# Four chunks of the second layer's modulation computed on VectorE in the first layer's MLP

**Profile.** The page is one execution under the profiler, slowest core; times in us unless marked ns, Lnnn a source line. Parts: engine busy times, 40 slices in busy tenths (PEclk is TensorE's granted clock), DMA queues, the critical chain, the costliest instruction groups (busy, mean ns, idle before and its releaser), DMA issues.

```text
span 1248.7 us, 20286 instructions
## 1 busy us (share of the span) xinstructions
PE 1235.4 (99%) x8200; PEld 1159.1 (93%) x8200; DVE 790.9 (63%) x1484; ACT 575.1 (46%) x949; POOL 130.2 (10%) x109
## 2 busy tenths in 40 slices
PE   7999999999999999999999999999999999999999
PEld 6977999889989999999989879998899999999998
DVE  5545576548778777773363656764495978777532
ACT  3435565533365444442244446645334655455321
POOL 0212000006400000000014200000092000000000
PEclk9999999999999999999999999999999999999999
DMA  9852233553733444448543312345446234343443
GB/s 371 308 198 87 80 107 123 189 193 105 267 135 123 154 159 161 148 154 285 190 184 136 129 68 95 104 147 178 154 165 240 102 119 135 119 135 119 135 143 127
DMA packets 52685, 195.68 MB, mean 157 GB/s; under 512 B 6320, under 2 KB 6736, under 8 KB 51440
## 3 DMA queue, kind: packets, MB, share of 16 engines
q1 hardware_dynamic: 52272, 193.69, 44.7%
q0 software_dynamic: 320, 0.69, 0.2%
HBM read 192.10 MB, written 2.26 MB: 156 GB/s over the span
## 4 chain that ended last, share of the span: by engine, by line
PE 94%; DVE 2%; DMA 2%; issue 1%; ACT 0%; SPq 0%; DVEq 0%
PE bank L1330 27%; PE bank L1332 26%; PE bank L1331 26%; PE bank L1289 2%; PE bank L1632 1%; PE bank L1612 1%; DMA start_ada<-start_ada 1%; DVE w_lo L912 1%; PE bank L1398 1%; PE bank L1402 1%; PE bank L1602 1%; PE bank L1403 1%; DMA ada<-ada_w 1%; PE bank L1587 1%; PE bank L1387 1%
## 5 line engine op out<-in xcount | busy, mean ns | idle before, releaser
L1330 PE MATMUL bank<-act_hi,w_hi 128*128 128x384 f32 x1368 | 465.9, 341 | 1.1 <-DVE act_lo L956 0.7
L1332 PE MATMUL bank<-act_hi,w_lo 128*128 128x384 f32 x1368 | 457.8, 335 | 0.0
L1331 PE MATMUL bank<-act_lo,w_hi 128*128 128x384 f32 x1336 | 446.8, 334 | 0.0
L912 DVE TENSOR_TENSOR w_lo<-w_raw,w_hi 128x1024 fp32r<-128x1024 f32 x251 | 314.5, 1255 | 188.7 <-ACT w_hi L599 188.2
L599 ACT ACTIVATE w_hi<-w_raw 128x1024 fp32r<-128x1024 f32 x251 | 264.2, 1053 | 160.8 <-DMA w_raw<-stream 160.6
L1330 PEld LDWEIGHTS bank<-act_hi,w_hi 128*128 128x128 f32 x1368 | 257.3, 188 | 13.6 <-issue 9.6
L1332 PEld LDWEIGHTS bank<-act_hi,w_lo 128*128 128x128 f32 x1368 | 256.9, 188 | 0.0
L1331 PEld LDWEIGHTS bank<-act_lo,w_hi 128*128 128x128 f32 x1336 | 251.1, 188 | 0.6
L1330 PE MATMUL bank<-mlp_hi,w_hi 128*128 128x384 f32 x352 | 118.7, 337 | 0.0
L1332 PE MATMUL bank<-mlp_hi,w_lo 128*128 128x384 f32 x352 | 118.3, 336 | 0.0
L1331 PE MATMUL bank<-mlp_lo,w_hi 128*128 128x384 f32 x352 | 118.3, 336 | 0.0
(11 more groups left out here) (235 smaller groups left out, 1530.5 us busy)
## 6 DMA issues: line engine op xcount, KB each, us to landing
w_raw<-stream SPq DMA_DIRECT2D x251, 512.0 KB, 3.3
ada<-ada_w SPq DMA_DIRECT2D x56, 512.0 KB, 4.3
start_ada<-start_ada SPq DMA_DIRECT2D x8, 1024.0 KB, 18.1
ada_norm<-ada_w SPq DMA_DIRECT2D x16, 512.0 KB, 5.6
ada_head_a<-ada_w SPq DMA_DIRECT2D x8, 512.0 KB, 5.4
start_raw<-start_w SPq DMA_DIRECT2D x8, 448.0 KB, 18.7
params<-params SPq DMA_DIRECT2D x2, 926.0 KB, 12.4
x<-x_in SPq DMA_DIRECT2D x2, 768.0 KB, 5.4
```

What stands on the lines that cost most here:

```text
L912: V.tensor_tensor(wlo[s][:, :], raw[s][:, :], whi[s][:, :].bitcast(F32), ALU.subtract).then_inc(lo_ready, 1)
L1330: T.matmul(out, wb[s][0][:, w, :], hi[k], start=first and k == 0, stop=False)
L1331: T.matmul(out, wb[s][0][:, w, :], lo[k], start=False, stop=False)
L1332: ins = T.matmul(out, wb[s][1][:, w, :], hi[k], start=False, stop=last and k == n - 1)
```

**Timings so far.**

| | us |
|---|---|
| timed executions | 1250.24, 1248.73, 1249.48; median 1249.48 |
| span of the profiled execution (its own time is not recorded apart from it) | 1248.7 |
| TensorE products busy | 1235.4 (99%) |
| TensorE weight loads busy | 1159.1 (93%) |
| VectorE busy | 790.9 (63%) |
| ScalarE busy | 575.1 (46%) |
| GpSimd busy | 130.2 (10%) |

**Computes.**

```python
mod = jnp.einsum('bd,de->be', jax.nn.silu(cond), p['w_ada']) + p['b_ada']      # cond: (1, 1024); w_ada: (1024, 6144)
sh1, sc1, g1, sh2, sc2, g2 = jnp.split(mod[:, None, :], 6, axis=-1)
h = _rms(x, p['g_norm1']) * (1 + sc1) + sh1
u = h @ p['w_in']                      # gates and the inputs of four token mixers
...                                    # pooling, differential attention, Fourier, latent attention
x = x + g1 * (merged @ p['w_out'])
h2 = _rms(x, p['g_norm2']) * (1 + sc2) + sh2
x = x + g2 * _conv_ffn(h2, p['w_up'], p['conv_w'], p['conv_b'], p['w_down'])
```

**Change tried.** Chunks 0, 1, 2 and 4 of the second layer are no longer products on TensorE. Their weights are stored by output row (128 output channels by 1024 inputs, 512 KB); VectorE multiplies such a tile by a condition that was spread over all partitions and sums each row in the same instruction, two instructions for each of 32 tiles, in the first layer's MLP. The tiles come through the two ring buffers. The conditions go out to memory and come back spread. Chunk 3 goes to where the eight units ahead of the second layer stood, chunk 5 stays.

```diff
@@ the order of the units, and the new schedule
-ADA_ORDER = ([(0, q, k) for q in range(6) for k in range(KD)]
-             + [(1, 0, k) for k in range(KD)]
-             + [(1, q, k) for q in (1, 2) for k in range(4)]
-             + [(1, q, k) for q in (1, 2) for k in range(4, KD)]
-             + [(1, q, k) for q in range(3, 6) for k in range(KD)])
+ADA_ORDER = [(0, q, k) for q in range(6) for k in range(KD)] + [(1, q, k) for q in (3, 5) for k in range(KD)]
...
-ADA_STEP = ([0] * 12 + [2, 0, 2, 2, 0, 2, 0, 2, 0, 2, 2, 2],) * 2
-ADA_TAIL = (0, 0)
-MOD_STEP = {18: 3}
+ADA_STEP = ([0] * 12 + [2, 0, 2, 2, 0, 2, 0, 2, 0, 2, 2, 2], [0] * STEPS_ALL)
+MOD_STEP = ({18: 3}, {})
+ROW_CHUNKS = (0, 1, 2, 4)
+ROWS = [(q, e) for q in ROW_CHUNKS for e in range(KD)]
+ROW_OPS = 2 * len(ROWS)
+UP_ROWS = [1 + (p % 3 == 2) for p in range(FB)]
+DOWN_ROWS = [1, 1, 2, 1, 2, 2] + [1, 1, 2] * 5 + [2, 2, 2]
+ROWS_AFTER = list(itertools.accumulate(UP_ROWS + DOWN_ROWS))
+HOLE_LOW = 3
@@ SyncE: loads
+            def load_rows(b):
+                if b >= 2:
+                    sp.wait_ge(rows_read, 2 * (b - 1))
+                sp.dma_start(ada[b % 2][:, :], ada_rows[b:b + 1, :, :].rearrange("a p n -> (a p) n")).then_inc(rows_loaded[b % 2], 16)
+
+            def load_rows_behind(o):
+                nonlocal row
+                while row < len(ROWS) and 2 * (row - 1) <= o:
+                    load_rows(row)
+                    row += 1
...
                 if l == 0:
                     sp.wait_ge(unit_done, FROM + SKIP)
+                    with nc.allow_non_contiguous_dma(reason="2048 numbers, once"):
+                        for t in range(2):
+                            sp.dma_start(cond_rows[t, :, :].rearrange("k p -> p k"), conds[:, :, t]).then_inc(spread_stored, 16)
...
                 if l < DEPTH - 1:
-                    load_ada(ring)
-                    load_ada(ring + 1)
-                    ring += 2
+                    sp.wait_ge(ada_done, RING[ring - 1] + 1)
+                    load_rows_behind(0)
+                    sp.wait_ge(spread_stored, 32)
+                    sp.dma_start(spread_t[:, :], cond_rows.rearrange("t k p -> (t k p)").unsqueeze(0).to_broadcast([P, 2 * D])
+                                 ).then_inc(spread_loaded, 16)
+                    sp.dma_start(bias_t[:, :], params[l + 1, :, PCOL["b_ada"][0]:PCOL["b_ada"][1]]).then_inc(spread_loaded, 16)
                 for i in range(U_UP // SLOTS):
                     for j in range(SLOTS):
                         load_unit(P0 + SLOTS + j, i)
-                    if l < DEPTH - 1 and 2 <= i < 2 + KD:
-                        load_ada(ring)
-                        ring += 1
+                    if l < DEPTH - 1 and i >= 1:
+                        load_rows_behind(ROWS_AFTER[2 * i - 1])
...
                         if 2 <= n < 2 + KD:
                             load_hole_ada(n - 2)
-                        if n in (5, 11, 17):
-                            load_ada(ring)
-                            load_ada(ring + 1)
-                            ring += 2
+                        load_rows_behind(ROWS_AFTER[FB - 1 + n])
@@ VectorE: products, bias, and where they stand
+                def row_products(o0, o1):
+                    for o in range(o0, o1):
+                        b, t = o // 2, o % 2
+                        q, e = ROWS[b]
+                        if o == 0:
+                            dve.wait_ge(spread_loaded, 32)
+                        if t == 0:
+                            dve.wait_ge(rows_loaded[b % 2], 16 * (b // 2 + 1))
+                        at = 8 * CHUNK[q] + e
+                        if o > 0:
+                            dve.wait_ge(rows_read, o)
+                        V.scalar_tensor_tensor(prod_t[:, :], ada[b % 2][:, :], 1.0, spread[:, t, :], ALU.mult, ALU.mult,
+                                               accum_out=mod[:, at, t:t + 1]).then_inc(rows_read, 1)
+
+                def row_bias(q):
+                    k0 = 8 * CHUNK[q]
+                    dve.wait_ge(rows_read, 2 * KD * (ROW_CHUNKS.index(q) + 1))
+                    ins = V.tensor_tensor(mod[:, k0:k0 + KD, :], mod[:, k0:k0 + KD, :],
+                                          bias_t[:, k0:k0 + KD].unsqueeze(2).to_broadcast([P, KD, 2]), ALU.add)
...
                             ins.then_inc(norm_full, 1)
-                        if k == 0 and n == 0 and l > 0:
-                            modulation(l, 1)
+                        if k == 1 and n == 0 and l > 0:
+                            dve.wait_ge(ada_done, HOLE_ADA + HOLE_LOW)
...
+                    dve.wait_ge(shift_ready, l)
                     norm(0)
-                    modulation(l, 2)
+                    modulation(l, 3)
...
                         low(glo[:, i * 2 + j, :], f[:, 3, :],
                             ghi[:, i * 2 + j, :]).then_inc(mlp_lo, 1)
+                        if l < DEPTH - 1:
+                            row_products(ROWS_AFTER[i * 2 + j] - UP_ROWS[i * 2 + j], ROWS_AFTER[i * 2 + j])
                 if l < DEPTH - 1:
                     dve.wait_ge(head_par_loaded, 16 * l + 32)
-                    modulation(l + 1, 0)
+                    row_bias(0)
                     scales(sc1, 8, "g1")
...
                         if u + 3 < U_DN:
                             split(D0 + u + 3)
+                        if l < DEPTH - 1:
+                            row_products(ROWS_AFTER[FB + u] - DOWN_ROWS[u], ROWS_AFTER[FB + u])
...
                 if l < DEPTH - 1:
+                    row_bias(1)
+                    row_bias(2)
+                    row_bias(4)
                     split(UNITS + 2)
@@ TensorE: products left out
-                    c = ATTN_ADA[l] + sum(ADA_STEP[l][:i])
-                    ring_ada(c, c + ADA_STEP[l][i])
-                c = ATTN_ADA[l] + sum(ADA_STEP[l])
-                ring_ada(c, c + ADA_TAIL[l])
+                    if l == 0:
+                        c = ATTN_ADA + sum(ADA_STEP[l][:i])
+                        ring_ada(c, c + ADA_STEP[l][i])
...
-                    if l < DEPTH - 1 and i in (1, 3, 5, 7):
-                        ring_ada(UP_ADA + i - 1, UP_ADA + i + 1)
...
-                        at = i * 4 + d
-                        if l < DEPTH - 1 and at in (1, 3, 5, 6):
-                            pair = DOWN_ADA + 2 * (1, 3, 5, 6).index(at)
-                            ring_ada(pair, pair + 2)
```

More of the change, by code:

```diff
@@ L12 @@
+import itertools
 import math
@@ L63 @@
 CHUNK = (1, 0, 2, 3, 4, 5)
-ADA_ORDER = ([(0, q, k) for q in range(6) for k in range(KD)]
-             + [(1, 0, k) for k in range(KD)]
-             + [(1, q, k) for q in (1, 2) for k in range(4)]
-             + [(1, q, k) for q in (1, 2) for k in range(4, KD)]
-             + [(1, q, k) for q in range(3, 6) for k in range(KD)])
+ADA_ORDER = [(0, q, k) for q in range(6) for k in range(KD)] + [(1, q, k) for q in (3, 5) for k in range(KD)]
 ADA_AT = {unit: c for c, unit in enumerate(ADA_ORDER)}
-ATTN_ADA = (HEAD + KD, 72)
+READ_AT = {pair: n for n, pair in enumerate([(0, q) for q in range(6)] + [(1, q) for q in (3, 5)])}
+ATTN_ADA = HEAD + KD
 MIX_ADA = (7, 9, 10, 12)
-NORM_ADA = (40, 88)
-UP_ADA, DOWN_ADA, HOLE_ADA = 48, 56, 64
-RING = [*range(16, 40), *range(48, 64), *range(72, 88)]
-ADA_STEP = ([0] * 12 + [2, 0, 2, 2, 0, 2, 0, 2, 0, 2, 2, 2],) * 2
-ADA_TAIL = (0, 0)
-MOD_STEP = {18: 3}
+NORM_ADA = (40, 56)
+HOLE_ADA = 48
+RING = range(16, 40)
+STEPS_ALL = 24
+ADA_STEP = ([0] * 12 + [2, 0, 2, 2, 0, 2, 0, 2, 0, 2, 2, 2], [0] * STEPS_ALL)
[7 more added lines that the diff above has]
+HOLE_LOW = 3
 STRIP = 32
@@ L134, in mod_bank @@
 def mod_bank(layer, q):
-    return (6, 0) if (layer, q) == (1, 2) else (7, 2 * P * (q % 2))
+    return 7, 2 * P * (q % 2)
 def score_bank(i, m):
@@ L158, in wait, with program @@
         self.eng.wait_ge(self.sem, self.n - but)
-def program(nc, stream, start_w, ada_w, start_ada, params, caches, consts, time_consts, x_in, cond,
+def program(nc, stream, start_w, ada_w, ada_rows, start_ada, params, caches, consts, time_consts, x_in, cond,
             y_out, k_out, v_out, ckv_out, krope_out):
@@ L180, in program @@
         late_t, _ = tile("gated_late", KD * TOK, o)
+        alo_at = -(-o // 32) * 32
         alo_t, o = tile("act_lo", KD * TOK, o, F32R)
@@ L245, in program @@
         glo_t, o = tile("mlp_lo", FB * TOK, o, F32R)
-        heada_t, heada_end = tile("ada_head_a", 8 * UNIT, o)
-        assert heada_end <= rt_end - 4 * 2 * LAT
+        heada_t, heada_end = tile("ada_head_a", (KD - HOLE_LOW) * UNIT, o)
+        headb_t, _ = tile("ada_head_b", HOLE_LOW * UNIT, alo_at)
+        spread_t, spread_end = tile("cond_spread", 2 * D, heada_end)
+        prod_t, prod_end = tile("row_products", D, spread_end)
+        bias_t, bias_end = tile("bias_next", ADA, prod_end)
+        assert bias_end <= rt_end - 4 * 2 * LAT
         norm_ada = [tile(f"ada_norm{n}", UNIT, top + 4 * UNIT * a)[0] for n, a in enumerate((0, 1, 2, 3, 4, 5, 8, 9))]
```

(59 more changed lines are left out.)

**Predicted.** TensorE was taken to set the time in the first MLP and the second layer's attention. Sum: 1249.5 - 16 (pairs) + 1 (VectorE) + 11 (late rows) + 1 (stores) = 1246.5 us; predicted 1246 us, range 1238 to 1254.

**Effect.** New time over old: 1.0084, so slower.

The changed kernel takes 1259.53 us (median of four runs, 1256.63 to 1260.80) against 1249.11 us in the same comparison: a ratio of 1.0084, 95% interval 1.0069 to 1.0099, thus 10.5 us slower. 1246 us was predicted. In what follows, one slow execution (1351.28 us at a mean granted clock of 0.849, of the kernel with products of 8 columns) is left out of the ratio.

A forecast was written before the change was run, and what follows sets the result against it.

The forecast's parts named there:

- Taking 16 pairs of modulation units off TensorE is worth 16 us: First MLP and second layer's attention: 16 pairs at 1.00 us each on the chain of waits leave TensorE, saving 16 us.
- What the transposition was worth: Ahead of the second layer's first products: transposition and bias go too, about 0.6 us, left out of the sum.
- VectorE with its 29 products in the up projection is about even with TensorE and costs 1 us: First MLP's up projection: three periods with four products need 25.2 us on VectorE against 24.96, about 1 us lost.
- The rival that made it 0.3 us dearer: Up projection: a product with accumulation costs VectorE 0.3 us more than the split; some 9 us more, kernel 1255 us.
- Three rows are issued too late and stall TensorE three times, 11 us in all: Up projection: products 8, 16 and 24 wait for late row loads; three stalls of 3.5 to 4 us, together 11.
- The stores cost 1 us, which no row prices: Early stores of 2,048 single numbers may hold up weight loads; no profile row prices them, 1 us allowed.
- The strongest way to the slow side: Up projection bound by VectorE through products 0.3 us dearer than the split: 1255 us; slower by over 0.2% had 0.22.

**Why the kernel became slower and not faster.**

Main cause: the change gives VectorE products whose rows are loaded too late, in two stretches, and because the splits and residuals that TensorE needs stand behind these products on VectorE, TensorE waits. With the row loads of the up projection issued one period earlier and the last products of the down projection moved ahead of the last three weight units, all work kept, the kernel took 1235.86 us where the kernel before took 1248.19 (ratio 0.9898) and the changed kernel's ratio is 1.0084. That is 23.2 us lost by placement alone. Storing 2,048 single numbers cost another 4.7 us (3.1 to 6.4). Against that stands what the change wins. It can be read on its own, in stretches of the profiled executions with next to no wait in them: 9.7 us in the first MLP (284.6 us before, 274.8 with the row loads one period earlier) and 8.5 us in the second layer, together 18.2. The parts then give 15.2 + 8.6 + 4.7 - 18.2 = 10.3 us, and 10.5 was measured.

Point by point:

- *Taking 16 pairs of modulation units off TensorE is worth 16 us.* Right in kind and about 2 us too small: 18.2 us. The eight pairs of the first MLP gave 9.7 us, 1.2 each and not the 1.0 read in the second layer's attention. The second layer's part was as forecast: from its first dense product to the end it took 1248.7 - 646.57 = 602.1 us before and 1257.1 - 663.47 = 593.6 us after, 8.5 us less for eight pairs. What the transposition was worth, left out of the sum, is not seen apart.
- *VectorE with its 29 products in the up projection is about even with TensorE and costs 1 us.* Right, or even less: with the loads early, no wait was left in that stretch. A product that waits for the one before took 1.26 us with the read of its sum, against 1.22 for the split it was priced by. The rival that made it 0.3 us dearer did not happen. With the products cut to 8 columns, and thus almost no work left in them, the kernel was still at 1.0016 of the time before.
- *Three rows are issued too late and stall TensorE three times, 11 us in all.* The mechanism and the three places were right (products 8, 16 and 24, counted from 0), the size a little small. The waits listed are 3.27 + 0.64 us each, 11.7 in all, where 3.5 to 4 each were forecast; by the starts of the products it is 4.4 each, 13.2 in all. In its working, VectorE was ready 0.2 to 0.5 us before TensorE ended the second pair of units, where 2 us were forecast, and the row landed 4.9 us after it, where 4.3 were. Loading the rows one period earlier gave 15.2 us back, 14.9 of it seen in this MLP at full clock.
- *The failed step: the prediction followed the products through the up projection and stopped there.* It had no term for the down projection's end. There, two products stand behind each of the last three units, and the last row's load needs the buffer that the fifth and sixth product from the end free. It started at 645.34 us and landed at 650.50, when TensorE had already ended its units at about 647; two products, two splits and the last residual followed, and TensorE waited 8.3 us and then ran at half the clock for a while, which cost 1.7 us more. Moving the last products ahead of the last three units, with all work kept, gave 8.6 us back. With this term of 10 us the sum is about 1256.5.
- *The stores cost 1 us, which no row prices.* The direction was right, the size not: the kernel before with these stores alone was 4.7 us slower (3.1 to 6.4). For about 10 us they held the DMA engines busy at under 80 GB/s, and a load of modulation weights behind them took 12.9 us to land where 4.3 is usual. The trace shows 1.5 us more of waiting there; the granted clock may account for more, which isn't shown. A term without a row stood in the sum as 1 us; the range should have carried it.
- *Range.* 1238 to 1254 us missed 1259.5 us; the two terms above are 10 + 4 us. The strongest way to the slow side was sought in the price of an instruction, not in the order of the work at the end of a layer.

**What to carry to other kernels.**

When work is moved to an in-order engine that has room, having room decides little; ask at each place what stands behind the new work in that engine's order and who waits for it. With two buffers, a load can't start before the work two tiles earlier is done, so it has only the time of the one tile between to land in: at the layer's end here 2.5 us of products against a load of 5.2 us. Where the buffer is free in time, what counts is the load's place in the order of the engine that issues it: one period earlier was worth 15.2 us. Look above all at the end of a stage: the next stage starts from the engine's last instruction, and work with no deadline of its own has no place in front of it.

**What the runs showed of the hardware.**

- A product with the sum of its rows shows as two records: 1.22 us for 128x1024 in float32, then 0.08 us for the read of the accumulator; a product that waits for the one before starts 1.26 us after it.
- VectorE and GpSimd both took longer when they ran together. In the changed kernel two products took 2.04 us in place of 1.22 while GpSimd added squares, and GpSimd's addition took 2.00 us where it took 1.00 us before the change. Timelines of VectorE and GpSimd in the changed kernel, then of GpSimd before:

```profile
635.00 2.04 DVE L976 SCALAR_TENSOR_TENSOR row_products<-ada,cond_spread 128x1024 f32<-128x1024 f32 x1
```

```profile
635.92 2.00 POOL L556 TENSOR_TENSOR wide<-wide 128x384 f32<-128x384 f32 x1
```

```profile
626.72 1.00 POOL L524 TENSOR_TENSOR wide<-wide 128x384 f32<-128x384 f32 x1
```

  The Trainium skill, "GPSIMD Engine Reference", section "1. Specifications", states that the two engines share their interfaces to the on-chip memory and contend when a VectorE instruction has two inputs there; the product has two, and these rows agree.
- TensorE's granted clock has two levels here, 2.4 GHz and 1.2 GHz. It fell to the lower one during the 8.3 us of rest (0.65 from 650 to 655 us, 0.50 from 655 to 660). In the kernel without products behind the last three units it also fell at all three stalls of 3.1 to 3.3 us (0.68 to 0.76 in the 5 us around each), while in the changed kernel's profile three stalls of the same length left it at 1.00. With products of 8 columns it fell at one of three stalls of 2.0 to 2.2 us (0.74 from 485 to 490 us). So such a stall can cost more than its own time, in some executions and not in others.
- A store of 1,024 numbers of 4 bytes from 128 partitions took longer to land than a weight unit of 512 KB: 10.9 us in the changed kernel (median of two), against 3.3.
